# A hybrid decoder block on one core: recurrence heads by block-wise scaling, retention heads written out, placing and last stage reordered

## The diff under test

1. Recurrence heads. No logarithms and exponentials: with f the gate itself, products of f over blocks of 1, 2, 4, ... 64 are built by pairwise multiplication, and from level to level the lower half of each block of k is multiplied by the total of its upper half, the upper half of each block of q by the total of its lower half, in place. The levels run from the shortest block to the longest. The next head's two projections are cut into eight pieces, laid one by one between the levels. Head loops and GpSimd's copy of the values are gone.
2. Retention heads. Loops written out; the rotation of the next head stands between the state updates, weight splits move a head ahead, and the next projection is cut into four parts between the steps.
3. Placing. Token rows get their gain on VectorE in place of GpSimd and are written by ScalarE's queue, router, choice and ranks are reordered, GpSimd makes one gather without effect early, and four expert loads wait for the first two gathers.
4. Last stage. Four products of p are made ahead (two are kept in a copy), the first rows are added in parts, the readback starts from the scatters themselves, and the last block of rows is finished in three column parts and two stores.

```diff
 def hgrn_heads(nc, dram, kept):
...
-                nc.scalar.activation(ga[:], ga[:], ACT.Ln, bias=lb[:, 1, bass.ds(i, 1)],
-                                     scale=lb[:, 2, bass.ds(i, 1)]).then_inc(sig, 1)
-                nc.scalar.activation(gb_[:], b[:], ACT.Exp).then_inc(since, 1)
...
+                nc.scalar.activation(f[:], sig_z[:], ACT.Identity, bias=lb[:, 1, i:i + 1],
+                                     scale=lb[:, 2, i:i + 1]).then_inc(f_ok, 1)
+                nc.scalar.activation(K[:, i % 2], sig_minus_z[:], ACT.Copy, scale=lb[:, 2, i:i + 1]).then_inc(k_ok, 1)
...
-            def exponents(l):
-                nc.vector.tensor_tensor(x_upper, upper, ref, ALU.subtract).then_inc(sub, 1)
-                nc.vector.tensor_tensor(x_lower, ref, lower, ALU.subtract).then_inc(sub, 1)
...
-                def products(l):
-                    nc.vector.tensor_tensor(x_upper, x_upper, halves(q[:], h)[1], ALU.mult).then_inc(mul, 1)
-                    nc.vector.tensor_tensor(x_lower, x_lower, halves(k[:], h)[0], ALU.mult).then_inc(mul, 1)
...
+            def block_totals(i):
+                dve.wait_ge(f_ok, i + 1)
+                for n in range(NL):
+                    h = 1 << n
+                    if n:
+                        dve.wait_ge(total_ok, NL * i + n)
+                    even, odd = even_odd(total(i, h))
+                    nc.vector.tensor_tensor(total(i, 2 * h), even, odd, ALU.mult).then_inc(total_ok, 1)
...
+            def scale(i, n):
+                h = 1 << (n - 1)
+                of_lower, of_upper = even_odd(total(i, h))
+                dve.wait_ge(paired, PAIRED * i + n + 1)
...
+                lower = halves(K[:, i % 2], h)[0]
+                nc.vector.tensor_tensor(lower, lower, bc(of_upper, 2, h), ALU.mult).then_inc(up, 1)
+                upper = halves(Q[:, i % 2], h)[1]
+                nc.vector.tensor_tensor(upper, upper, bc(of_lower, 2, h), ALU.mult).then_inc(up, 1)
...
+            for i in range(HG_HEADS):
+                scale(i, 1)
+                mask(i, 0)
+                mask(i, 1)
+                scale(i, 2)
+                mask(i, 2)
+                if i + 1 < HG_HEADS:
+                    ring.split_lo(dve, i + 1, 1)
+                for n in range(3, PAIRED):
+                    scale(i, n)
+                    mask(i, n)
+                if i + 1 < HG_HEADS:
+                    block_totals(i + 1)
+                if i + 2 < HG_HEADS:
+                    ring.split_lo(dve, i + 2, 0)
+                states(i, 0)
+                states(i, 1)
+                if i + 1 < HG_HEADS:
+                    queries(i + 1)
...
+            for i in range(HG_HEADS):
+                early = 1 if i == 0 else 0
...
+                if early:
+                    next_piece(0)
+                pair(i, 0)
+                for n in range(1, PAIRED):
+                    pair(i, n)
+                    next_piece(early + n - 1)
+                keys(i, 0)
+                keys(i, 1)
+                next_piece(early + 6)
+                updates(i, 0)
+                updates(i, 1)
+                next_piece(early + 7)
+                output(i, 0)
+                output(i, 1)
...
 def retention_heads(nc, dram, kept):
...
+                states(0)
+                states(1)
+                if i + 1 < RET_HEADS:
+                    by_cos(i + 1)
+                states(2)
+                if i + 2 < RET_HEADS:
+                    ring.split_lo(dve, i + 2, 1)
+                states(3)
+                if i + 1 < RET_HEADS:
+                    by_sin(i + 1)
...
+                project(i + 1, 0, (0,))
                 keys(0)
                 pair(0)
+                project(i + 1, 0, (1,))
                 keys(1)
                 pair(1)
+                project(i + 1, 1, (0,))
                 updates(0)
+                project(i + 1, 1, (1,))
                 updates(1)
...
 def second_part(nc, dram, kept, out):
...
+                V.tensor_tensor(rows[:, t % 2, cols], x2[:, t, cols], gain_row[:, cols], ALU.mult).then_inc(row_gained, 1)
...
+                act.dma_start(dram["rows"][t * P:(t + 1) * P, :], rows[:, t % 2, :]).then_inc(rows_out[t % 2], 16)
...
             sp.wait_ge(slots_ok, 1)
-            for n in (9, 10):
+            for e in range(2):
+                sp.wait_ge(gathered[e], 16)
+            for n in (7, 8, 9, 10):
                 chunks.load(sp, dram, n)
...
-            sp.wait_ge(results_ok, 1)
+            scatter_waits(sp)
             for t in range(TT + 2):
...
+            nc.gpsimd.memset(tok[:], FAR).then_inc(zeroed, 1)
...
+            pool.indirect_dma_start(g4s[:, 0:2, :].rearrange("p t g -> p (t g)"), None, dram["desc"],
+                                    bass.IndirectOffsetOnAxis(ap=tok[:, 0:1], axis=0),
+                                    bounds_check=P - 1, oob_is_err=False).then_inc(warmed, 16)
...
-            proj(0)
-            proj(1)
+            for t in range(LEAD + 2):
+                proj(t)
             turn_rows(0)
```

More of the change, by code:

```diff
@@ L453, in first_weights, with project_block @@
     return [w_in[:, :, c:c + P] for c in cols]
-def project_block(nc, pe, ring, kept, i, u, sums, per_done, then=None):
+def project_block(nc, pe, ring, kept, i, u, sums, per_done, halves=(0, 1)):
     pe.wait_ge(ring.lo_ok, 2 * i + u + 1)
-    for half in range(2):
+    for half in halves:
         cols = slice(half * HALF, (half + 1) * HALF)
@@ L463, in project_block @@
                             kept["hT_lo"][:, k, cols]) for k in range(KT)])
-    mm.then_inc(per_done, 1)
+    if 1 in halves:
+        mm.then_inc(per_done, 1)
 def hgrn_heads(nc, dram, kept):
     NL = len(LEVELS)
+    PAIRED, UP = NL + 1, 2 * NL
+    PIECES = [(half, part) for half in range(2) for part in range(2)]
     with Memory(nc, "hgrn") as m:
[L478 to L481, removed]
+        sig_z, sig_minus_z, sig_q = m.sb("sig_z", [P, S]), m.sb("sig_minus_z", [P, S]), m.sb("sig_q", [P, S])
+        f, q = m.sb("f", [P, S]), m.sb("q", [P, S])
+        Q, K, totals = m.sb("q_scaled", [P, 2, S]), m.sb("k_scaled", [P, 2, S]), m.sb("totals", [P, 2, S])
         k_tok = m.sb("k_tok", [P, TT, P])
-        v = m.sb("v", [P, TT, HG_DV])
         scores = m.sb("scores", [P, TT, HG_CHUNK])
@@ L513, in hgrn_heads, with z_of, outs, total @@
         SU = 15
+        kv = [[pairs[:, n].rearrange("p t c -> p (t c)").rearrange("p (t v) -> p t v", v=P) for n in range(2)],
+              [turned[0], turned[1]]]
         block = m.block()
+        def z_of(i):
+            return sums[:, 1].rearrange("p a b -> p (a b)")
+        def outs(half):
+            return sums[:, 1, half].rearrange("p (t v) -> p t v", v=P)
+        def total(i, h):
+            start = S - 2 * S // h
+            return f[:] if h == 1 else totals[:, i % 2, start:start + S // h]
+        def even_odd(t):
+            v = t.rearrange("p (n two) -> p n two", two=2)
+            return v[:, :, 0], v[:, :, 1]
+        def halves(t, h):
+            v = t.rearrange("p (n two h) -> p n two h", two=2, h=h)
+            return v[:, :, 0, :], v[:, :, 1, :]
         @block.sync
@@ new lines, in gates_q @@
+            def gates_q(i):
+                act.wait_ge(projected, 2 * i + 2)
+                if i:
+                    act.wait_ge(q_ok, i)
+                nc.scalar.activation(sig_q[:], sums[:, 0].rearrange("p a b -> p (a b)"), ACT.Sigmoid).then_inc(sig, 1)
+            gates_z(0)
+            ring.split_hi(act, 1, 0)
+            gates_q(0)
+            ring.split_hi(act, 1, 1)
+            for i in range(HG_HEADS):
+                if i + 1 < HG_HEADS:
+                    gates_z(i + 1)
+                if i + 2 < HG_HEADS:
+                    ring.split_hi(act, i + 2, 0)
+                for half in range(2):
+                    act.wait_ge(k_turned, 2 * i + half + 1)
+                    nc.scalar.copy(k_tok[:, 4 * half:4 * half + 4, :], turned[half][:]).then_inc(k_tok_ok, 1)
+                if i + 1 < HG_HEADS:
+                    gates_q(i + 1)
+                if i + 2 < HG_HEADS:
+                    ring.split_hi(act, i + 2, 1)
@@ L633, in _ @@
-            gated(0)
-            def head(i):
-                dve.wait_ge(qk, 3 * i + 3)
-                def products(l):
-                    h = LEVELS[l]
-                    x_lower, x_upper = halves(X[:, l % 3, :], h)
-                    dve.wait_ge(expd, NL * i + l + 1)
-                    nc.vector.tensor_tensor(x_upper, x_upper, halves(q[:], h)[1], ALU.mult).then_inc(mul, 1)
-                    nc.vector.tensor_tensor(x_lower, x_lower, halves(k[:], h)[0], ALU.mult).then_inc(mul, 1)
[L645 to L659, removed]
-                        nc.vector.scalar_tensor_tensor(
-                            out=state[:, c + 1, :], in0=state[:, c, :],
-                            scalar=ends[:, c:c + 1],
-                            in1=(kv, outs)[c % 2][:, (c // 2) % 4, :], op0=ALU.mult, op1=ALU.add).then_inc(state_ok, 1)
```

(231 more changed lines are left out.)

696 lines of the change are left out of this document (361 added, 335 removed).

## The program it belongs to

```python
def hgrn2_mix(q, f_logit, i, g, lb, norm_g):            # 4 heads, dk = dv = 128, chunks of 64
    qf = silu(q)
    log_f = logaddexp(log(lb), log1p(-lb) + log_sigmoid(f_logit))
    k = -expm1(log_f)
    ...
    def step(state, inp):
        b = cumsum(lf, axis=2)
        decay = exp(where(causal, b[t] - b[s], -inf))
        scores = einsum('bhtk,bhsk,bhtsk->bhts', q_, k_, decay)
        o = scores @ v_ + (q_ * exp(b)) @ state
        new_state = exp(b_last) * state + (k_ * exp(b_last - b)).T @ v_
    ...
def retention_mix(q, k, v, g, pos, norm_g):             # 4 heads, dk 128, dv 256, chunks of 128
    qh, kh = rotary(q) * RET_DK ** -0.5, rotary(k)
    def step(R, inp):
        o = ((q_ @ k_.T) * intra) @ v_ + (q_ @ R) * inter
        R = chunk_decay * R + (k_ * to_state).T @ v_
    ...
merged = sigmoid(ga) * (ya @ w_branch_a) + sigmoid(gb) * (yb @ w_branch_b)
x = x + merged @ w_out
h2 = rmsnorm(x, ffn_norm)
x = x + hier_moe(h2, ...)         # group top-1, expert top-2, 32 experts 1024 -> 256 -> 1024
x = x + sigmoid(rmsnorm(x, ple_norm) @ w_ple_gate) * (p @ w_ple_proj)
return rmsnorm(x, final_norm)
```

## Baseline

| | |
|---|---|
| median of 3 | 1621.48 us (1618.0 to 1621.55) |
| profiled execution | 1621.46 us, span 1619.6 us |
| mean granted TensorE clock | 0.95 |
| TensorE busy | 1464.4 us, 90% |
| VectorE busy | 805.5 us, 50% |
| ScalarE busy | 644.6 us, 40% |
| GpSimd busy | 108.0 us, 7% |
| DMA | 205.7 MB, mean 127 GB/s |

### One profiled run, no edit

The page is one execution under the profiler, slowest core; times in us unless marked ns, Lnnn a source line. Parts: engine busy times, 40 slices in busy tenths (PEclk is TensorE's granted clock), DMA queues, the critical chain, the costliest instruction groups (busy, mean ns, idle before and its releaser), DMA issues. The chain is left out here.

```text
span 1619.6 us, 19494 instructions
## 1 busy us (share of the span) xinstructions
PE 1464.4 (90%) x7862; PEld 1222.1 (75%) x7862; DVE 805.5 (50%) x971; ACT 644.6 (40%) x760; POOL 108.0 (7%) x86
## 2 busy tenths in 40 slices
PE   6999789869886899979999999999699999995997
PEld 5887667757665688858888888988588888884786
DVE  5410677763332553421222113415489999885654
ACT  5310455421111432211111113133288888885554
POOL 0000000000000000000000000012312222221000
PEclk9999799979999899989999999999599999997999
DMA  6201100004212111122122113721689999994231
GB/s 222 79 1 39 33 14 14 26 4 115 53 26 51 28 41 51 39 61 59 58 69 61 58 58 124 254 92 53 264 322 380 389 385 389 383 370 182 79 110 46
DMA packets 103767, 205.66 MB, mean 127 GB/s; under 512 B 12944, under 2 KB 72976, under 8 KB 90128
## 3 DMA queue, kind: packets, MB, share of 16 engines
q1 hardware_dynamic: 94480, 187.88, 33.1%
q0 software_dynamic: 9216, 16.80, 2.8%
HBM read 188.38 MB, written 28.84 MB: 134 GB/s over the span
## 5 line engine op out<-in xcount | busy, mean ns | idle before, releaser
L1248 DVE TENSOR_TENSOR two_chunk_lo<-two_chunk_raw,two_hi 128x2048 fp32r<-128x2048 f32 x96 | 217.2, 2287 | 21.0 <-ACT two_hi L1244 20.8
L1244 ACT CAST two_hi<-two_chunk_raw 128x2048 fp32r<-128x2048 f32 x96 | 181.2, 1918 | 7.1 <-DMA two_chunk_raw<-w_e 7.1
L220 DVE TENSOR_TENSOR mix_w_lo<-mix_w_raw,mix_w_hi 128x1024 fp32r<-128x1024 f32 (+1 forms) x58 | 67.6, 1170 | 215.3 <-ACT mix_w_hi L216 215.3
L173 PE MATMUL two_banks<-mix_hT_hi,mix_w_hi 128*128 128x512 f32 x256 | 100.5, 393 | 10.0 <-DVE mix_w_lo L220 10.0
L2241 PE MATMUL two_banks<-two_hi,two_xT_hi 128*128 128x512 f32 x256 | 104.0, 406 | 4.2 <-DVE two_xT_lo L1584 4.2
L216 ACT CAST mix_w_hi<-mix_w_raw 128x1024 fp32r<-128x1024 f32 (+1 forms) x58 | 56.9, 986 | 111.6 <-PE two_banks L175 93.2
L2243 PE MATMUL two_banks<-two_hi,two_xT_lo 128*128 128x512 f32 x256 | 101.3, 396 | 0.0
L2242 PE MATMUL two_banks<-two_chunk_lo,two_xT_hi 128*128 128x512 f32 x256 | 101.3, 396 | 0.0
L174 PE MATMUL two_banks<-mix_hT_lo,mix_w_hi 128*128 128x512 f32 x256 | 100.3, 392 | 0.0
L175 PE MATMUL two_banks<-mix_hT_hi,mix_w_lo 128*128 128x512 f32 x256 | 100.3, 392 | 0.0
L173 PE MATMUL gate_gates<-mix_hT_hi,mix_w_hi 128*128 128x512 f32 x192 | 76.5, 398 | 4.5 <-DVE mix_w_lo L220 4.5
(11 more groups left out here) (288 smaller groups left out, 3360.2 us busy)
## 6 DMA issues: line engine op xcount, KB each, us to landing
two_chunk_raw<-w_e SPq DMA_DIRECT2D x102, 1024.0 KB
mix_w_raw<-w_in SPq DMA_DIRECT2D x44, 512.0 KB, 3.8
two_r<-results SPq DMA_DIRECT2D x16, 512.0 KB, 5.0
vals_w_raw<-w_in SPq DMA_DIRECT2D x12, 512.0 KB, 8.6
heads_values<-x SPq DMA_DIRECT2D x8, 512.0 KB, 11.5
reten_swapped<-reten_raw SPq DMA_DIRECT2D x8, 512.0 KB, 5.3
mix_w_raw<-w_b SPq DMA_DIRECT2D x8, 512.0 KB, 4.8
two_x<-x SPq DMA_DIRECT2D x8, 512.0 KB, 6.5
```

The costliest lines, as they stand in the source:

```text
L173: nc.tensor.matmul(out, sh, mh, start=(k == 0), stop=False)
L220: self.nc.vector.tensor_tensor(self.lo[:, u, 0:kt], self.raw[:, u, 0:kt], self.hi[:, u, 0:kt].bitcast(F32), ALU.subtract).then_inc(self.lo ...
L1244: self.nc.scalar.copy(self.high(n)[:], self.raw(n)[:]).then_inc(self.hi_ok, 1)
L1248: self.nc.vector.tensor_tensor(self.low(n)[:], self.raw(n)[:], self.high(n)[:].bitcast(F32), ALU.subtract).then_inc(self.lo_ok, 1)
```

## Expected

The prediction took TensorE to bound the kernel almost everywhere, with the change acting where it stands still. Terms of minus 26, 17, 8 and 10 and plus 4 took 57 us off 1621: about 1564 us, range 1538 to 1592.

## Timing with the edit

Faster: a run takes 4.9% less time than it did.

The kernel takes 1541.13 us (1540.26 to 1542.48, four runs) against 1620.84 us before (four runs): ratio 0.9506, 95% interval 0.9493 to 0.952, 79.7 us less. The traced execution has a span of 1538.4 us against 1619.6 us.

| stage | before, us | after, us | difference |
|---|---|---|---|
| norm, values | 155.7 | 154.8 | -0.9 |
| recurrence heads | 210.2 | 175.3 | -34.9 |
| retention heads | 183.6 | 165.9 | -17.7 |
| gates, merge | 463.0 | 463.8 | +0.8 |
| output projection, routing, placing | 150.5 | 138.2 | -12.3 |

A forecast was written before the change was run, and what follows sets the result against it.

The forecast's parts named there:

- the chain and its cover: Recurrence heads: in-place scaling makes a strict chain, covered between two levels by a quarter of the next projection, about 2.7 us.
- Ten us off each of three recurrence heads: Recurrence heads: dropped exponents, scan, products and exponentials, with projection pieces as cover, take 10 us off each of three heads.
- The last head stays bare and may lose 3 to 5 us: Last recurrence head: no next projection covers its levels, so it may lose 3 to 5 us.
- the term of minus 26: Recurrence heads: 10 us off each of three heads and something off the clock's dips, together minus 26 us.
- Retention heads minus 17: Retention heads: waits for last rotation (14.1 us) and weight splits (10.4 us) nearly go, first head gains wait: minus 17 us.
- 6 us of new wait for the first head's rotation: First retention head: about 6 us of wait added, since only half a projection covers its rotation.
- Placing minus 8: Around placing: the first gather (11.4 us) and the steps ahead of it shorten, minus 8 us.
- Experts plus 4: Experts' stage: loads moved behind the first gathers take some back beside a full TensorE, plus 4 us.
- Last stage minus 10: Last stage: early projections cover the first sum of expert rows (10.0 us) and the tail is split, minus 10 us.
- The way to slower: Narrow-block scaling costs some 50 us on VectorE, expert loads come 11 us late: near 1630 us; chance of slower 0.04.
- The factor of four: VectorE in the recurrence heads: scaling narrow blocks by a broadcast factor costs four times the half-tile rows, some 50 us.

## Afterwards

### Why the prediction was right, and where its sum fell short

The forecast was 1564 us, 1538 to 1592; the kernel takes 1541.1 us against 1620.8. Direction and range held, the range only just: the time lies 3 us inside its lower end. The likeliest time was 23 us too high, because the sum took 57 us off where the span lost 81.2. Of the 24 us that the sum missed, 8.9 lie in the recurrence heads, 8.0 in the experts, 4.3 around placing, 2.2 in the last stage and 0.7 in the retention heads.

**Main cause.** The recurrence heads gave 34.9 of the 81.2 us (their stage fell from 210.2 to 175.3 us), because TensorE no longer stands waiting between their levels and at their start, and they gave it by two things together. With the block-wise scaling kept and the next head's projections laid undivided again, the stage took 208.2 us (2.0 less than before; this is the fastest of that kernel's runs, and at their median, 6.3 us slower, nothing is gained). With the projections cut into pieces and each half of a head's outputs summed in a bank of its own, but the old logarithms and exponentials, it took 201.5 us (8.7 less). Both make 34.9, so about 24 us belong to neither alone. (The first of these kernels also keeps the new order of the levels and the written-out loops; no run takes these apart from the scaling.)

The reason is in the traces: scaling in place leaves a wait of 1.4 us at each level, which is only hidden where a quarter of a projection lies behind it; and the pieces have to be taken from the blocks that used to cover the start of the next head, which works only when that start is short. With the old start TensorE waited 4.3 to 4.5 us for q at the first pairs of each of the four heads. The prediction had the first half of this, the chain and its cover, and did not name the second, the start of a head. Of the stage's 34.9 us, 26.0 are idle time that went (43.5 to 17.5 us) and 8.9 are less busy time for the same number of products, at a higher clock (busy 166.7 to 157.8 us, mean granted clock 0.87 to 0.93).

The Trainium skill gives interleaving as a general advice ("Perfetto Trace Analysis", section Optimization Strategy: where the busiest engine changes over time, interleaving such stretches may help). This case agrees: 8.7 us for the interleaving with the old arithmetic, 34.9 us with the shorter chain.

Point by point:

- *Ten us off each of three recurrence heads.* Right: 12.2, 9.4 and 9.9 us (2.7 of the 12.2 are a piece of projection that now lies ahead of the first head's first pairs).
- *The last head stays bare and may lose 3 to 5 us.* This step failed. It gained 1.5 us (37.9 to 36.4). The start of the first head, which the sum did not name, gained 1.9 (26.6 to 24.7): the 4.5 us that TensorE waited there for q are gone, and the piece of 2.7 us is in. The last head of the kernel before was just as bare: it waited for scores, scaled operands and states, and VectorE did 25.8 us of work in it against 20.5 after. Its levels after (start and length of TensorE's rows, and the first level's stretch with its granted clock, 0.50), and then a covered head's:

```profile
300.66 1.97 PE L711 MATMUL hgrn_pairs<-hgrn_q_scaled,hgrn_k_scaled 128*64 128x64 f32 x32 [1.39 <-DVE hgrn_q_scaled L620]
304.03 1.98 PE L711 MATMUL hgrn_pairs<-hgrn_q_scaled,hgrn_k_scaled 128*64 128x64 f32 x32 [1.40 <-DVE hgrn_q_scaled L620]
```
```profile
300.66:304.03 3.37, 1.97 (x32) 1.79 (x32) 2.00 (x6) 0.00 (x0) 0.00 (x0) 0.50 0.02 5
```
```profile
227.04 1.15 PE L711 MATMUL hgrn_pairs<-hgrn_q_scaled,hgrn_k_scaled 128*64 128x64 f32 x32
...
231.06 1.15 PE L711 MATMUL hgrn_pairs<-hgrn_q_scaled,hgrn_k_scaled 128*64 128x64 f32 x32
```

  A bare level takes 3.37 us, its pairs at half the clock (1.97 against 1.15 us); a covered one takes 4.02 us, of which 2.7 are projection. So the term of minus 26 was minus 34.9: 5.5 us more from the last head, 1.9 from the first head's start, 1.5 from the other three.
- *Retention heads minus 17: a 14.1 us wait for the last rotation and 10.4 us for weight splits nearly gone, 6 us of new wait for the first head's rotation.* The size held (minus 17.7), in part by luck. The early rotation carried it, as forecast: put back behind the outputs, the kernel took 1554.8 us, 13.7 us more. But the waits that the sum named gave 11.3 us, not 17: the last head still waits 3.8 us for its rotation; of the weight splits' 10.4 us two waits of 3.2 went and the 3.9 at the stage's start stayed; and the first head got 5.4 us of new wait, 4.8 of it for a split that stands on VectorE behind the first half of the rotation. The rest came from what the sum did not name, mainly the waits for the retention state (4.6 to 1.1 us). TensorE's rows after, in the first head (two) and the last:

```profile
359.80 0.47 PE L174 MATMUL reten_sums<-mix_hT_hi,mix_w_hi 128*128 128x512 f32 x1 [4.75 <-DVE mix_w_lo L221]
...
367.71 0.66 PE L965 MATMUL reten_keys<-kept_ident,reten_rot 128*128 128x128 f32 x4 [0.60 <-DVE reten_rot L902]
...
474.45 1.12 PE L965 MATMUL reten_keys<-kept_ident,reten_rot 128*128 128x128 f32 x4 [3.81 <-DVE reten_rot L902]
```

- *Placing minus 8.* Mis-sized: minus 12.3. The gather's wait gave 3.5 us; 3.7 us more came from the waits of the router's turned rows for the output projection's sums (3.9 to 0.2 us), and about 5 are less busy time at a higher clock, which the sum left out (busy 131.4 to 126.4 us, granted clock 0.88 to 0.92). This and the last stage are read from the two traces; no run changed them alone.
- *Experts plus 4, for the loads that were moved behind the gathers.* Wrong in sign: minus 4.0. With the loads ahead of the gathers again the kernel took 1540.9 us, the same time, though the first gather then waited 11.1 us in place of 7.9. In the middle of the stage TensorE was busy for 59.3 to 60.0 of every 60 us at a DMA share of 1.00 to 1.01, before and after. ScalarE, which splits the weights, waited 11.7 us for them in place of 7.1, and this did not reach TensorE. Most of the 4 us (3.3) comes from the stage's end: the last stage's first product waited 3.7 us until ScalarE had emptied the banks of the experts' last rows. After the change it is summed in a bank that these rows do not hold and waits 0.4 us.
- *Last stage minus 10.* Nearly right: minus 12.2. The first sum's wait fell by 5.8 us, the waits for split operands by 4.0 (from 2.4 and 1.9 to 0.3), and from the end of the last product to the end of the span it is 7.8 us in place of 9.1.
- *The way to slower: narrow blocks scale at four times the price, loads come 11 us late.* Neither happened: at block length one a scaling took 693 ns (k) and 686 ns (q) as at all others, and the loads' place did not show in the time. The factor of four came from no row.

### What to carry to other kernels

When a serial chain of small steps runs beside a large product for the next round, cut the product into pieces about as long as a step of the chain and lay them between the steps; but count what the undivided block was covering before, and shorten that chain first, or the wait only moves there (here 5.5 us a head to the outputs, then 4.3 to 4.5 us a head to the next q). Test such a pair of changes each alone and together: here at most 2.0 and 8.7 us became 34.9. A wait that a change removes can be worth more than its length, where the products behind it run at a lower clock (26.0 us of idle time went, and 8.9 us of busy time with it). And a longer wait in a trace need not show in the time: with the expert loads ahead of the gathers again the first gather's wait was 3.2 us longer and the kernel as fast; 1.5 of the 3.2 us came back in the experts' stage, the rest is within what the traces differ by.

### What the runs showed of the hardware

- Switching functions on ScalarE. In the recurrence heads before, table loads stood at the logarithm, at the exponential behind it, at q's sigmoid and at the first exponential behind that in each of four heads, and at the gate's sigmoid in three:

```profile
L558 ACT ACT_TABLE_LOAD x4 | 5.1, 1283 | 0.1
L561 ACT ACT_TABLE_LOAD x4 | 5.1, 1283 | 0.1
L567 ACT ACT_TABLE_LOAD x4 | 5.1, 1283 | 0.1
L545 ACT ACT_TABLE_LOAD x4 | 5.1, 1283 | 0.1
L553 ACT ACT_TABLE_LOAD x3 | 3.8, 1283 | 0.1
```

  After, one is left in the stage (a sigmoid's, 1283 ns). The 1283 ns are what the Trainium skill states in "ScalarE: Activation LUTs", section What ACT_TABLE_LOAD costs; it adds a drain that makes 2.66 us of each switch. This trace shows none: in the first head before, the load for the logarithm starts 0.01 us behind the sigmoid ahead of it, and the logarithm 0.02 us behind the load, so this switch cost 1.3 us.

```profile
167.89 1.02 ACT L554 ACTIVATE hgrn_sig_minus_z<-hgrn_sums 128x1024 f32<-128x1024 f32 x1
168.92 1.28 ACT L558 ACT_TABLE_LOAD   x1
170.22 1.25 ACT L558 ACTIVATE hgrn_sig_z<-hgrn_sig_z,hgrn_lb 128x1024 f32<-128x1024 f32 x1
```

- TensorE's clock. The 426 products of one middle head took 37.8 us of busy time at a granted clock of 1.00 (after) and 39.4 us at 0.93 (before). The last head after the change idles 15.4 of its 36.4 us, in waits of 0.9 to 4.0 us, and stands at a mean of 0.71: the clock fell to 0.50, the lower level of 1.2 GHz, behind a wait of 2.2 us at its third pairs, and stayed there for about 20 us, over the levels with a wait of 1.4 us each. It rose during the products for the state, which run without a wait. The pairs at the lower level took 1.97 us; those of a head without idle time took 1.15.
- A factor that is broadcast on VectorE. The 48 half-tile scalings of the kernel after (128x512, float32) took 691 to 695 ns for k and 683 to 689 ns for q, with the factor repeated over runs of 1 to 32 elements: the length of the run did not matter.
